# Single-flight weight casts, tables between modulation rows, early context chunks, and zeroing on ScalarE

### Which function is being tuned?

```python
sh1, sc1, g1, sh2, sc2, g2 = adaln(c, w_ada, b_ada)              # c @ (1024 x 6144), twelve blocks of 512 columns
u_c, v_c = mixer_inputs(ctx, csh1, csc1, lp)                     # 256 context tokens
y_c, ctx_finals = s5_bidirectional(u_c, lp, zero, need_output=False)
u_x, v_x = mixer_inputs(x, sh1, sc1, lp)                         # 4096 latent tokens
y_x, _ = s5_bidirectional(u_x, lp, ctx_finals, need_output=True)
x = x + g1 * mixer_output(y_x, u_x, v_x, lp)
x = x + g2 * hmoe(modulate(rms_norm(x, norm2_g), sh2, sc2), lp)  # 32 experts, 1024 -> 256 -> 1024
return rms_norm(x, final_norm_g)
```

### Which lines change?

Seven things are done. (1) A cast waits for the one just before it instead of the one before that. (2) In the modulation stage the casts start after the last row, and there are three instead of four; the outer products are split in halves and put between the evictions of the rows. (3) The 32 context loads are issued at tiles 4 to 19 of the projection, into a buffer Zc of their own, and transposed in one group at the end. (4) In the scans the load of rot for round q+3 is issued in round q, behind wst; 13 casts instead of 12. (5) One whole cast goes into the end of the Fourier stage, and the output projection has 20 parts instead of 24. (6) xs2 has three buffers instead of two. (7) In routing ScalarE clears wbuf and xg, by an activation with scale 0, instead of GpSimd by memset.

```diff
         def cast_part(e, k, i, parts):
             n, w = ncast[0], WROW // parts
-            if n >= 2:
-                e.wait_ge(s_cast[n % 2], 16 * (n // 2))
+            if n >= 1:
+                e.wait_ge(s_cast[(n - 1) % 2], 16 * ((n - 1) // 2 + 1))
...
-                e.wait_ge(s_mrow, 12)
-                for k in range(4):
+                e.wait_ge(s_mrow, 14)
+                for k in range(3):
                     cast(e, k)
...
-                mrow(7)
...
-                e.wait_ge(s_pe, 8)
-                for hf in range(2):
-                    st(e.tensor_copy(out=bias_x[:, hf * 512:(hf + 1) * 512], in_=PS(4 + hf)))
-                e.tensor_copy(out=bias_c, in_=PS(6)).then_inc(s_bn, 1)
-                mrow(9)
...
-                mrow(10)
...
-                outer(PhRe, PhIm, W["w2re"], W["w2im"], Bre, Bim)
+                mrow(7)
+                e.wait_ge(s_pe, 8)
+                for hf in range(2):
+                    st(e.tensor_copy(out=bias_x[:, hf * 512:(hf + 1) * 512], in_=PS(4 + hf)))
+                e.tensor_copy(out=bias_c, in_=PS(6)).then_inc(s_bn, 1)
+                outer(0, *phi_args)
+                mrow(8)
+                outer(1, *phi_args)
+                mrow(9)
+                outer(0, *g2_args, neg_im=True)
+                mrow(10)
+                outer(1, *g2_args, neg_im=True)
                 mrow(12)
...
-                outer(G2[:, :, 0, :], G2[:, :, 1, :], T["LKR"][:, :, 0:8], T["LKI"][:, :, 0:8], Cre, Cim, neg_im=True)
...
+        Zc = A.alloc([32, 128], BF16)
...
-                for k in range(4, 9):
+                for k in range(3, 8):
                     cast(e, k, B_PARTS)
...
+                    if ti == 4:
+                        e.wait_ge(s_zcst, 32)
+                    if 4 <= ti < 20:
+
+                        for n in (2 * (ti - 4), 2 * (ti - 4) + 1):
+                            j, c = n // 8, n % 8
+                            e.dma_start(out=Zc[n:n + 1].rearrange("p g (s h) -> p g s h", s=8),
+                                        in_=zc_r[c:c + 1, j * 8:(j + 1) * 8, :].rearrange("c s (g h) -> c g s h", g=32)).then_inc(s_zcl, 16)
...
-                for j in range(4):
-                    if j < 2:
-                        e.wait_ge(s_ut, 12 + 4 * j)
-                    else:
-                        e.wait_ge(s_cu, j - 1)
-                    for c in range(8):
-                        e.dma_start(out=Zs[j % 2][c:c + 1].rearrange("p g (s h) -> p g s h", s=8),
-                                    in_=zc_r[c:c + 1, j * 8:(j + 1) * 8, :].rearrange("c s (g h) -> c g s h", g=32)).then_inc(s_zcl[j % 2], 16)
...
-                for j in range(4):
-                    e.wait_ge(s_zcl[j % 2], 128 * (j // 2 + 1))
-                    for g in range(32):
-                        i = e.transpose(PSB(6)[:, j * 256 + g * 8:j * 256 + g * 8 + 8], Zs[j % 2][0:8, g, :], ident_b[0:8, 0:8])
-                    i.then_inc(s_cu, 1)
+                e.wait_ge(s_zcl, 512)
+                for g in range(32):
+                    i = e.transpose(PSB(6)[:, g * 32:(g + 1) * 32], Zc[0:32, g, :], ident_b[0:32, 0:32])
+                i.then_inc(s_cu, 1)
...
+                for q in range(3):
+                    e.dma_start(out=rot[q], in_=rot_scr[q]).then_inc(s_rot[q], 16)
                 for q in range(16):
-                    if q >= 3:
-                        e.wait_ge(s_p, 4 * (q - 2))
-                        e.wait_ge(s_m, 4 * (q - 2))
-                    e.dma_start(out=rot[q % 3], in_=rot_scr[q]).then_inc(s_rot[q % 3], 16)
                     if q >= 1:
                         e.wait_ge(s_wsc2, q)
                     e.dma_start(out=wst, in_=w_out_r[q // 2, q % 2]).then_inc(s_wld, 16)
+                    if q + 3 < 16:
+                        e.wait_ge(s_p, 4 * (q + 1))
+                        e.wait_ge(s_m, 4 * (q + 1))
+                        e.dma_start(out=rot[q % 3], in_=rot_scr[q + 3]).then_inc(s_rot[q % 3], 16)
...
-                    if q < 12:
-                        cast(e, 9 + q)
+                    if q < 13:
+                        cast(e, 8 + q)
...
+                e.wait_ge(s_F, 28)
+                cast(e, 21)
                 e.wait_ge(s_rf, 1)
...
-        x1, xs2 = ring_of(3, [1024], F32), ring_of(2, [1024], BF16)
+        x1, xs2 = ring_of(3, [1024], F32), ring_of(3, [1024], BF16)
...
-                parts = [(k, i) for k in range(21, 27) for i in range(E_PARTS)]
+                parts = [(k, i) for k in range(22, 27) for i in range(E_PARTS)]
...
-                    if t >= 2:
-                        e.wait_ge(s_xT2, t - 1)
-                        e.wait_ge(s_tst[t % 2], 16 * (t // 2))
-                    e.tensor_scalar(out=xs2[t % 2], in0=x1[t % 3], scalar1=st2[:, t, 2:3], scalar2=None, op0=ALU.mult).then_inc(s_xs2, 1)
+                    if t >= 3:
+                        e.wait_ge(s_xT2, t - 2)
+                        e.wait_ge(s_tst[t % 3], 16 * (t // 3))
+                    e.tensor_scalar(out=xs2[t % 3], in0=x1[t % 3], scalar1=st2[:, t, 2:3], scalar2=None, op0=ALU.mult).then_inc(s_xs2, 1)
...
-                for b in range(4):
-                    e.memset(xg[b], 0.0).then_inc(s_zero, 1)
-                for b in range(NST):
-                    e.memset(wbuf[b], 0.0).then_inc(s_zero, 1)
                 for k in range(29, 32):
                     cast(e, k)
...
+                for b in range(1):
+                    e.activation(out=wbuf[b].rearrange("p (r c) -> p r c", c=128), in_=ident_b.unsqueeze(1).to_broadcast([128, 48, 128]), func=AF.Identity, scale=0.0).then_inc(s_zero, 1)
...
+                for b in range(4):
+                    e.activation(out=xg[b].rearrange("p (r c) -> p r c", c=128), in_=ident_b.unsqueeze(1).to_broadcast([128, 8, 128]), func=AF.Identity, scale=0.0).then_inc(s_zero, 1)
+                for b in range(1, NST):
+                    e.activation(out=wbuf[b].rearrange("p (r c) -> p r c", c=128), in_=ident_b.unsqueeze(1).to_broadcast([128, 48, 128]), func=AF.Identity, scale=0.0).then_inc(s_zero, 1)
+                e.wait_ge(s_zero, 4 + NST)
```

More of the change, by code:

```diff
@@ L515, in _ @@
                 tt(W["w2im"], W["t1"], W["t2"], ALU.add)
-                mrow(10)
[L518 to L534, removed]
-                        else:
-                            tt(di, PH1, PH2, ALU.add)
@@ new lines, in outer @@
+                def outer(gh, dre, dim, wr, wi, Xre, Xim, neg_im=False):
+                    gs = slice(gh * 16, gh * 16 + 16)
+                    wrb = wr[:, gs, :].unsqueeze(3).to_broadcast([128, 16, 8, 16])
+                    wib = wi[:, gs, :].unsqueeze(3).to_broadcast([128, 16, 8, 16])
+                    xrb = Xre[:, gs, :].unsqueeze(2).to_broadcast([128, 16, 8, 16])
+                    xib = Xim[:, gs, :].unsqueeze(2).to_broadcast([128, 16, 8, 16])
+                    dr = dre[:, gs, :].rearrange("p g (s h) -> p g s h", s=8)
+                    di = dim[:, gs, :].rearrange("p g (s h) -> p g s h", s=8)
+                    tt(PH1, wrb, xrb, ALU.mult)
+                    tt(PH2, wib, xib, ALU.mult)
+                    tt(dr, PH1, PH2, ALU.subtract)
+                    tt(PH1, wrb, xib, ALU.mult)
+                    tt(PH2, wib, xrb, ALU.mult)
+                    if neg_im:
+                        ts(PH1, PH1, -1.0, ALU.mult)
+                        tt(di, PH1, PH2, ALU.subtract)
+                    else:
+                        tt(di, PH1, PH2, ALU.add)
@@ L538, in _ @@
                 for b in range(3):
                     e.wait_ge(s_rst[b], 16 * len(range(b, 16, 3)))
-                outer(PhRe, PhIm, W["w2re"], W["w2im"], Bre, Bim)
+                phi_args = (PhRe, PhIm, W["w2re"], W["w2im"], Bre, Bim)
+                g2_args = (G2[:, :, 0, :], G2[:, :, 1, :], T["LKR"][:, :, 0:8], T["LKI"][:, :, 0:8], Cre, Cim)
+                mrow(7)
+                e.wait_ge(s_pe, 8)
+                for hf in range(2):
+                    st(e.tensor_copy(out=bias_x[:, hf * 512:(hf + 1) * 512], in_=PS(4 + hf)))
@@ L584, in build_nc @@
         s_d1, s_zcst = sems("b_", "dft1 zcst")
-        s_zcl = [sem("b_zcl0"), sem("b_zcl1")]
+        s_zcl = sem("b_zcl")
         s_xt = [sem(f"b_xt{b}") for b in range(4)]
@@ L624, in _ @@
                 e.dma_start(out=a_w[31], in_=Asb[31 % 3]).then_inc(s_ast[31 % 3], 16)
-                e.wait_ge(s_zcst, 32)
-                for j in range(4):
-                    if j < 2:
-                        e.wait_ge(s_ut, 12 + 4 * j)
-                    else:
-                        e.wait_ge(s_cu, j - 1)
-                    for c in range(8):
-                        e.dma_start(out=Zs[j % 2][c:c + 1].rearrange("p g (s h) -> p g s h", s=8),
-                                    in_=zc_r[c:c + 1, j * 8:(j + 1) * 8, :].rearrange("c s (g h) -> c g s h", g=32)).then_inc(s_zcl[j % 2], 16)
                 for b in range(3):
@@ L746, in _ @@
                 u_ev(3)
-                e.wait_ge(s_cu, 4)
```

(22 more changed lines are left out.)

### What did one profiled run look like?

How to read it: one execution, slowest core, us unless ns; L and a number is a source line. 1 busy time by engine, 2 the same in 40 slices (tenths; PEclk the granted TensorE clock), 3 DMA queues, 4 the chain that set the end, 5 groups by cost and what they waited for, 6 DMA issues and landing times. The chain is left out here.

```text
span 1818.7 us, 25911 instructions; the slowest of 8 cores (1784.0 to 1818.7 us)
## 1 busy us (share of the span) xinstructions
PE 1079.4 (59%) x6915; PEld 532.2 (29%) x6915; DVE 1075.3 (59%) x1953; ACT 729.8 (40%) x1618; POOL 470.3 (26%) x491
## 2 busy tenths in 40 slices
PE   3569032788817655577686878402799999893000
PEld 1111011344403222244443444202344444441000
DVE  0574453455517555685554556596477667666787
ACT  0110002555527555575553444200455555553232
POOL 3000000110002222230111111351455555453564
PEclk9789566899959787789888989755799999997555
DMA  6658916995357777633269998453888878674985
GB/s 148 210 183 252 122 25 145 188 196 163 116 35 100 109 107 104 97 72 114 87 158 212 207 218 238 134 92 97 303 284 272 275 267 283 219 260 156 314 306 205
DMA packets 132494, 321.60 MB, mean 177 GB/s; under 512 B 33209, under 2 KB 55689, under 8 KB 126994
## 3 DMA queue, kind: packets, MB, share of 16 engines
q0 software_dynamic: 37104, 137.48, 37.4%
q1 hardware_dynamic: 90900, 178.01, 30.9%
q10 hardware_dynamic: 4352, 4.46, 0.7%
HBM read 397.97 MB, written 130.55 MB: 291 GB/s over the span
## 5 line engine op out<-in xcount | busy, mean ns | idle before, releaser
L1779 PE MATMUL ps<-arena 128*128 128x512 bf16 x768 | 184.2, 383 | 17.9 <-issue 17.9
L211 POOL DMA_DIRECT2D wscr<-w_exp x75 | 42.2, 564 | 412.0 <-DMA wscr<-w_exp 171.7
L1820 ACT ACTIVATE arena<-ps,arena 128x128 bf16<-128x128 bf16 x384 | 144.2, 463 | 5.1 <-PE ps L1768 5.0
L352 PE MATMUL ps<-arena 128*2 128x512 f32 x192 | 94.5, 654 | 84.5 <-DMA arena<-w_ada 74.9
L1708 POOL DMA_INDIRECT arena<-wscr,arena x96 | 95.5, 994 | 141.5 <-PE ps L1768 123.3
L1881 DVE TENSOR_TENSOR arena<-ps,arena 128x512 bf16<-128x512 f32 x192 | 123.2, 683 | 12.8 <-DMA o_scr<-arena 10.0
L1864 DVE TENSOR_SCALAR arena<-ps,arena 128x128 bf16<-128x128 bf16 x384 | 104.7, 334 | 21.7 <-PE ps L1768 21.7
L1716 POOL DMA_INDIRECT arena<-t_scr,arena x96 | 95.8, 998 | 75.3 <-issue 63.4
L1732 POOL DMA_INDIRECT arena<-o_scr,arena x64 | 92.0, 1438 | 76.6 <-DVE arena L1890 42.0
L868 POOL TENSOR_TENSOR arena<-arena 128x256 f32<-128x256 f32 x64 | 51.5, 832 | 221.3 <-DVE arena L1078 221.3
L1797 PE MATMUL ps<-arena 128*128 128x512 bf16 x384 | 99.3, 381 | 3.9 <-DVE arena L1881 3.8
(11 more groups left out here) (257 smaller groups left out, 2541.7 us busy)
## 6 DMA issues: line engine op xcount, KB each, us to landing
arena<-x SPq DMA_DIRECT2D x64, 512.0 KB, 13.4
wscr<-w_exp POOLq DMA_DIRECT2D x21, 1536.0 KB, 19.0
arena<-w_ada SPq DMA_DIRECT2D x12, 2048.0 KB, 10.8
o_scr<-arena SPq DMA_DIRECT2D x96, 256.0 KB
x_scr<-arena SPq DMA_DIRECT2D x32, 512.0 KB, 12.5
arena<-x_scr SPq DMA_DIRECT2D x32, 512.0 KB, 8.7
y<-arena SPq DMA_DIRECT2D x32, 512.0 KB, 5.3
wscr<-w_exp POOLq DMA_DIRECT2D x24, 384.0 KB, 13.1
```

Source lines behind the costliest of these rows:

```text
L352: i = e.matmul(PS(nrow % 2)[0:2, :], lhsT=scol[:, kc, :], rhs=wa[n % 2][:, kc, :], start=(kc == 0), stop=(kc == 7))
L1779: i = e.matmul(PS(2 + b), lhsT=xgT[b][:, kc, :], rhs=wbuf[k % NST][:, kc * 512:(kc + 1) * 512], start=(kc == 0), stop=(kc == 7))
L1820: i = e.activation(out=xgT[k % 2][:, kc, :], in_=PSB(k % 2)[:, kc * 128:(kc + 1) * 128], func=AF.Identity, scale=a2c[:, kc:kc + 1], bias=s ...
```

### How fast was the old version?

| | |
|---|---|
| time, median of 3 | 1811.87 us |
| the profiled execution's own time | 1820.26 us |
| its span, slowest of 8 cores | 1818.7 us |
| PE / DVE / ACT / POOL busy | 1079.4 / 1075.3 / 729.8 / 470.3 us |
| mean granted clock of TensorE, slowest core | 0.818 |
| casts wscr<-w_exp | 75 transfers: 21 of 1536 KB, 24 of 384 KB, 30 of 256 KB |

### What was predicted before the run?

The prediction took waits of one engine for a single transfer or neighbour as the bound, read stage by stage: 52 + 28 + 25 + 5 + 15 = 125 us off 1811.87 gives 1687 us, 8 in 10 between 1650 and 1735.

### Did it help?

The edit saved 6.0% of the run time.

The changed kernel took 1697.99 us (median of 10 runs, 1691.09 to 1712.28), the kernel before 1810.9 us (10 runs). The ratio is 0.9396, 95% interval 0.935 to 0.9442: faster by 6.0%, about 113 us. The profiled execution took 1697.81 us.

What follows compares the result with a forecast made beforehand.

Steps and rivals of the forecast that it cites:

- forecast 52 us off: Modulation: VectorE's 43.29 us idle for the last weight block and some 10 us of further waits go; 52 us taken off.
- The step that failed: Modulation: the third cast waits for the second, and the stage can't close before; counted within the 52 us.
- forecast 28 us off net: Projection: moving 32 context loads that hold ScalarE 35.7 us takes 36 us off; 8 us come back.
- The cast still in flight at the start: Projection: a cast running at its start, with the loads' need of transfer time, gives 8 us back.
- forecast 25 us off: Scans: rounds become about 17.5 us against 20.3, with a thirteenth cast; 25 us off.
- the five waits of 13 us: Scans: VectorE waits 64.4 us in five waits for rotation tables asked for too late.
- the brake on the gain: Scans: rounds would fall to about 13 us, but one whole cast per round, held singly, keeps them near 17.5 us.
- The price of single casts: Scans: a single cast lands in 16.6 us at best, 18.3 typically, so rounds take about 17.5 us.
- The way to end slower that was named: Single casts of about 24 us stretch scan rounds, output tiles and routing, for about 1830 us; chance of slower 0.02.
- forecast 5 us off: Output projection: third xs2 buffer removes 37.2 us of store waits, but GpSimd blocks on the cast before; 5 us off.
- forecast 15 us off: Routing: clearing on ScalarE takes 18 us off a 19.79 us copy; casts may end after VectorE; 15 us off.
- The 3 us set aside: Routing: five casts in a row may end after VectorE, so 15 us are counted where 18 us go.

### Why was the prediction right in the sum and wrong inside its steps?

The forecast was 1687 us with a range of 1650 to 1735; measured were 1697.99 us. The main cause of the gain of 113 us is that stretches in which one engine stood idle were removed or shortened, in four stages (means of the cores, one profiled execution each): modulation -32.4 us, projection -39.2, scans -27.6, routing -18.8. Three things did most of it. Small loads were taken out from behind the last tile of the projection (28 us by themselves), memsets were taken off GpSimd, where they held a VectorE copy (19 us by themselves), and one cast was in flight instead of two, so that no load beside it landed very late: going back to two in the changed kernel costs 9.8 us in the projection and 15.4 in the scans, gives 9.7 back in the output projection, and takes the whole from 1697.99 to 1719.32 us. The sum of the forecast, 125 us, came near because misses of both signs cancelled. That is luck in part.

- **Modulation: forecast 52 us off, measured 32.4.** VectorE's wait of 43.29 us for the last weight row did vanish, and its last instruction of the stage came at 224 us. The step that failed was that the stage closes once the third cast has been issued. It closes when the last cast has landed: with three casts, the last issued at 241.57 us and landed 12.6 us later, the next stage began at 256.07 us. With two casts in the stage it closed 12.7 us earlier. With the three casts let go two weight rows earlier it took 224.5 us instead of 253.6, and the whole kernel 1665.91 us. The reason given for the vanished wait was that the block is loaded before any cast. That was so (it landed in 8.0 us), but it was not needed: in that last kernel a cast runs beside the block again and VectorE doesn't wait. There the block landed in 24.7 us, in the kernel before, beside two casts in flight, in 63.8, so the greater part of that wait was the second cast, and the tables between the rows cover what is left. This split is an estimate from landing times; neither part was run alone. Deferring the casts was a loss of 29 us inside a gain.

- **Projection: forecast 28 us off net, measured 39.2.** The moved context loads were sized well: alone, in the kernel before, they take the stage from 247 to 218.6 us, 28 us, including what they cost in transfer time. Left out was that single casts help the stage: with two casts in flight the changed kernel needs 218.1 us for it, with one 208.3. The cast still in flight at the start, which was to cost something, wasn't there: the stage before closed 1.9 us after its landing.

- **Scans: forecast 25 us off, measured 27.6; near in size, wrong in cause.** The forecast took the five waits of 13 us for the rotation tables as a request made too late, and single casts as the brake on the gain. Single casts were the gain. With the late request put back into the changed kernel the scans take 255.0 us against 255.9, and VectorE waits for no table. With the early request but two casts in flight they take 271.3 us, and VectorE waits up to 16 us for the small loads of w_out instead. The early request shows in this stage only while two casts are in flight: alone, in the kernel before, it took the scans to 262.6 us from a mean of 276.6, and the whole time stayed the same (ratio 0.9959). With two casts in flight the slowest small loads took 28.6 us (tables, asked for late) and 29.0 (w_out, tables asked for early) to land, with one 17.2 and 15.8. The wait was named after the load that was late; what made it late was the second cast. The Trainium skill, DMA: Bandwidth & Descriptors, section on queues, rings and completion order, says that each DMA engine goes round its queues packet by packet; the landing times fit queues that share the same engines, but no run here shows the packets' order. The price of single casts was also set too high: 17.5 us a round against 20.3 before, where from cast to cast the slowest cores show 16.0 against 20.0 (12 steps from 487.3 to 679.2 us, 11 from 556.1 to 776.4). The way to end slower that was named, single casts of about 24 us, did not come: the 22 whole casts of the changed kernel landed in 14.2 us in the median. That the size came near is luck in part: the scans of the unchanged code took 270.6 to 283.5 us in three profiled kernels, so the gain is 15 to 28 us by which of them it is measured against. And the forecast was read from the slowest core, whose scans took 299.0 us, against 253.0 on the slowest core of the changed kernel.

- **Output projection: forecast 5 us off, measured 0.** Both effects were foreseen, but what single casts cost here was set too low. With two casts in flight the changed kernel takes 248.9 us for this stage, so the third buffer and four fewer cast parts are together worth about 10 us against the 258.5 of before. Single casts take 9.7 us back, because GpSimd issues casts and also computes the power that every tile needs: VectorE's 37.2 us of waits for the store became 36.3 us of waits for GpSimd.

- **Routing: forecast 15 us off, measured 18.8.** The copy fell from 19.79 to 0.69 us when the memsets left GpSimd (the 1.2 us of the forecast belong to a copy of this size that reads PSUM); that part alone takes the stage of the kernel before from 94.2 to 75.0 us. The 3 us set aside for casts that end after VectorE were not needed: the last was issued at 1107.22 us, the casts of this stage took at most 14.3 us to land, and VectorE ended at 1124. The Trainium skill, SBUF — State Buffer, section on who interferes with whom, says that a VectorE copy in a two-port mode and a GpSimd instruction exclude each other for a whole instruction. The trace fits this kind of stall and shows a longer one: the copy began at 1187.88 us and ended 0.55 us after the last of the memsets of 5.24 us each, so almost four of them went past while it stood.

### What carries over to other kernels?

Ask of a late small load what else was in flight when it was asked for: here limiting a bulk stream to one transfer took the slowest landing of small loads from up to 29 us to under 18 (their median did not fall everywhere: 9.5 to 13.8 us for one kind), and asking for them earlier gained nothing once that was done. But don't let the engine that issues the bulk stream wait for it in order if it also has a piece of every tile's work. And when a stage closes for all engines, look at when its last background transfer lands, not when it is issued: letting the same casts go some 38 us earlier made this kernel another 1.7% faster (0.9237 against 0.9396).

### What did the runs show of the hardware that was not expected?

- The modulation stage doesn't close before GpSimd's last transfer has landed, though no wait for it is written there: the last cast landed 12.6 us after its issue with three casts, 13.0 with two, 13.5 with early ones, and each time SyncE's first load of the next stage went out 1.9 us after that landing.
- The same 2048 KB load of weights landed in 8.0 us with no cast beside it, in 24.7 us beside single casts, and in 63.8 us beside casts two in flight.
- A VectorE copy of 128x1024 f32 stood through several back-to-back GpSimd memsets (19.79 us against 0.69), while two-input VectorE operations beside the same memsets kept their length: two of 128x256 f32 took 0.95 us beside them and 0.96 us without.
- Three casts of 1536 KB that start after the last row cost modulation the same whether one or two are in flight (253.6 and 254.0 us).
